# Hybrid decoder layer on eight cores: one parameter load, a fuller opening, mid-group transposes, later x tiles, and another split of the PSUM banks

## The chip, the cores and the metric

The kernel runs on the 8 cores of one Trainium2 chip. Each core computes one of the 8 batch elements (2048 tokens of 2048 features); the cores share the memory, but exchange nothing. The metric is the device time of the slowest core in microseconds (us). In the texts PE is TensorE (matmuls), DVE is VectorE, ACT is ScalarE, POOL is GpSimd (here it issues the weight loads), and SP is SyncE (it issues all other transfers).

## What is computed

The reference, cut to what matters:

```python
h = rmsnorm(x, attn_norm_w)
qa, ka, va, qs, ksw, vs = split(h @ w_in)         # 3*1024, 1024, 256, 256 columns
# group A, 8 heads: two 64-wide softmax maps each, causal, ALiBi
a = softmax(q0 k0^T/8 - slope*dist) - lam * softmax(q1 k1^T/8 - slope*dist)
oa = rmsnorm(a @ va, subln_w) * (1 - lambda_init)
# group B: 16 query heads over 4 kv heads, window of 128, a learned sink per head in the softmax
ob = softmax([qs ksw^T/8 - slope*dist, sink])[..., :-1] @ vs
x = x + concat(oa, ob) @ w_out
h = rmsnorm(x, ffn_norm_w)
x = x + (silu(h @ w_gate) * (h @ w_up)) @ w_down   # 5632 wide
out = rmsnorm(x, final_norm_w)
```

## The kernel before

Everything is kept transposed: features on the 128 partitions (16 tiles, index d or k), tokens along the free axis in four groups of 512 (index tg). A class `Plan` writes one list of steps by a fixed recipe, and each engine's program walks that list and issues its own part of each step; so the order on every engine is that of the list. A "group" (`Dense`) is one accumulation in one PSUM bank: 16 matmuls of 128x512 for q, k (attention projections), o (output projection), g, u, d (FFN); 32 matmuls of 128x256 for v.

Opening (`Plan.build`, first loop). Per token group tg: step x (SP has loaded four quarters of x, 1 MB each; ACT squares 16 tiles, DVE scales them to bf16 as hT and adds the squares up: `prepare`, L951), then on PE the q group, S (the sum of squares over partitions, L805), the k group, B (the reciprocal root spread to all partitions, L814), and two v groups. The evictions ("ev") of a token group's six banks come after the next x step: q and k by DVE (L974), v by ACT (L879). ACT can square for the next tile only once it has emptied B (L929). Only V for units 0 and 1 is made here. Four small loads of parameters stand on SP around the first x tile, and the constants made of them stand ahead of every step on DVE and ACT.

Attention. There are 16 units: heads 7 to 2 of group A (units 0 to 5), eight pairs of window heads (units 6 to 13), heads 1 and 0 of group A (units 14, 15). A unit has four jobs (one per tg), a job has items. An item is two score matmuls (one for each map or head, L755), two exps by ACT into pT (L848, which frees the score banks), a mask by DVE where needed (L1009, L1013), and, LAG = 2 items later, the value matmuls (L781). Units 0 to 4 have 36 items each, unit 5 has 32, a window unit has 8, units 14 and 15 have 19 and 12: 307. While unit s runs, PE fills in, between the items, the projections of unit s+1: `run_jobs` (L260) spreads their cost evenly over the items, less a reserve of 12 matmuls (6 in window units) that goes ahead of the first values of each job (`pv`, L286). The v groups of the next V set, where `VSET` has one for unit s+1, are filler too: in units 1, 3 and 5 (and in unit 13).

PSUM has 8 banks. During attention groups and transposes take banks 0 and 1 in turn, scores rotate over banks 2, 3, 4, and values use 5, 6, 7. When a job's last values are done, step f1 on DVE divides by the softmax sums and frees banks 5 to 7 (`diff_output`, L1017), and in the same step makes the head's squares (L1039 to L1043); POOL takes the root; f2 normalises into obf (L1067). PE transposes obf (L796) ahead of the next group that begins, and ACT copies it to OB.

Weights come in pieces of 0.5 MB (bf16) through 5 slots; POOL loads the piece r+5 once the last group that reads piece r is done.

Output projection. First half (tg 0 and 1): the residual x is loaded into X2 by four transfers of 2 MB (step xa, L1254), each freeing a quarter of the tiles; its first groups are filler to the last attention job. Second half (`outproj_b`, L409): 32 groups; x tile n is loaded into one of 8 buffers XS, the eviction adds to it (L999), and SP stores it to x2s (step sq, L1270). Then comes the step xl:

```python
    self.step("xl", n + 8)                         # L426
    ...
    SP.wait_ge(s_xt[j % 8], 16 * (j // 8))         # second_half_x(j): the store of tile j - 8 has landed
    SP.wait_ge(s_sq, sq_at[(j - 8) // 2, 2 + j % 2])
    SP.dma_start(out=XS[:, j % 8, :], in_=xT[...]).then_inc(s_xl[j % 8], 16)   # L1240
```

SP works its steps off in order, so it issues nothing while it waits. The FFN follows in two halves of 1024 tokens; in its second half the outputs of the first are stored, and x2s is read back into X2 in four transfers (step xr).

Of the kernel before, what the change touches and what calls it, by code (L numbers as in the profile page):

```python
# [31 lines left out]
VSET = {0: 0, 2: 1, 4: 2, 6: 4, 14: 3}  # L32
# [115 lines left out]
class Plan:  # L148


    def __init__(self):
# [5 lines left out]
        self.piece_last = []  # L157
        self.empty = {"q": 0, "k": 0, "v": 0, "x2": 0, "g": 0, "u": 0}
# [15 lines left out]
    def piece(self, *p):  # L174
        self.pieces.append(p)
        self.piece_last.append(-1)
        return len(self.pieces) - 1
# [40 lines left out]
    def release(self, n):  # L218

        for r in self.groups[n].pieces:  # L220
            if r in self.final and self.final[r] == id(self.groups[n]):
                self.step("ld", r + NSLOT)
# [8 lines left out]
    def fill(self, cost):  # L231

        self.owed += cost
        while self.rest and self.owed >= 0.5:
            grp = self.rest[0]
            if self.done == 0:
                while self.transposes:
                    self.step("tr", self.transposes.pop(0), self.bank())
                self.current = self.begin(grp)
            k = min(grp.count - self.done, max(1, int(self.owed / grp.cost + 0.5)))  # L240
            self.step("mm", self.current, self.done, self.done + k)
            self.owed -= k * grp.cost
            self.done += k
            if self.done == grp.count:
# [4 lines left out]
                self.after_group()  # L249

# [9 lines left out]
    def run_jobs(self, jobs, reserve):  # L260
# [12 lines left out]
        for its in lists:  # L273
            for it in its:
# [9 lines left out]
                self.fill(each / 2)  # L284

    def pv(self, i, boundary):  # L286
# [3 lines left out]
        if self.items[i].last:  # L290
            j = self.items[i].job
            self.step("f1", j)
            self.due.append([1, j])

    def later(self):
        for d in list(self.due):
            d[0] -= 1
            if d[0] < 0:
# [3 lines left out]
                self.transposes.append(d[1])  # L302

    def drain(self, last_masks=True):
# [4 lines left out]
        for i in range(n - LAG, n):  # L309
            self.fill(3)  # L310
            self.later()
            self.pv(i, 6)
        for _ in range(3):
# [4 lines left out]
    def build(self):  # L318
# [4 lines left out]
        for tg in range(4):  # L323
            self.step("x", tg)
            if tg == 0:
                first = self.projections([0])
                for grp in first:
                    for r in grp.pieces:
                        self.final[r] = id(grp)
                for r in range(NSLOT):  # L330
                    self.step("ld", r)
            else:
                for n in waiting:
                    self.step("ev", n)
            q, k = first[tg], first[4 + tg]
            v = first[8 + 2 * tg:10 + 2 * tg]
            waiting = [self.whole(q, False)]
            self.step("S", tg, self.bank())
            waiting.append(self.whole(k, False))
            self.step("B", tg, self.bank())  # L340
            waiting += [self.whole(x, False) for x in v]
        for n in waiting:
# [991 lines left out]
```

## Times and profile before

| | |
|---|---|
| Three runs shown | 3428.53, 3586.67, 3111.75 us (median 3428.53) |
| The profiled execution's own time | 3107.51 us |
| Its span, slowest core (core 6) | 3106.3 us |
| Spans of the eight cores | 3095.4 to 3106.3 us |
| Mean granted clock of PE | 0.98 of 2.4 GHz |
| Busy on core 6: PE, DVE, ACT, POOL | 2866.7, 863.1, 677.1, 238.4 us |
| HBM read and written | 413.37 MB, 25.17 MB |

The profile is one execution of the program, and its times are from the span's start. "Busy" is the time in which an engine works on an instruction; "idle <- X" is the time that it stood before an instruction, and what ended it. Lines such as L736 are those of the kernel before. On core 6 some 285 of 16364 matmul records are missing, nearly all of them inside dense stretches.

### The profile page before, as it was taken

What the parts mean: (1) busy time and instruction counts of PE and PEld (TensorE: products, weight loads), DVE (VectorE), ACT (ScalarE), POOL (GpSimd) and SP (SyncE); (2) the same over time, 40 slices, a digit from 0 to 9 for tenths busy, and PEclk for the clock granted to TensorE, in tenths of its full rate; (3) what the DMA queues carried; (4) which work ended last, traced back from release to release, by engine and by line L of the source; (5) the groups of instructions that cost most, each with busy time, mean ns of one, the idle gap of its engine ahead of it and who ended that gap; (6) DMA issues with size and microseconds to landing.
All of it is one profiled execution on the core that took longest, in us unless ns stands there. A gap on an engine that the chain in (4) does not pass through costs nothing.

```text
span 3106.3 us, 43155 instructions; the slowest of 8 cores (3095.4 to 3106.3 us)
## 1 busy us (share of the span) xinstructions
PE 2866.7 (92%) x16079; PEld 1404.7 (45%) x16364; DVE 863.1 (28%) x1895; ACT 677.1 (22%) x1205; POOL 238.4 (8%) x419
## 2 busy tenths in 40 slices
PE   3799998988877897899999999999999999999997
PEld 1446464634543443444444444444444444444443
DVE  3542424254333352221211121114221200120025
ACT  2466666544342111100000000012000000000011
POOL 0000000000000010000000000000000000000011
PEclk9899999999998998899999999999999999999998
DMA  7311111111105566564444444445794444444468
GB/s 199 74 23 24 19 25 18 22 28 22 28 15 149 95 134 147 140 136 72 78 77 79 72 77 77 80 70 80 156 211 77 78 76 75 77 78 76 75 108 198
DMA packets 89801, 259.94 MB, mean 84 GB/s; under 512 B 8960, under 2 KB 9216, under 8 KB 89600
## 3 DMA queue, kind: packets, MB, share of 16 engines
q0 software_dynamic: 51264, 181.43, 36.4%
q1 hardware_dynamic: 38336, 75.74, 7.9%
q8 instruction: 138, 2.26, 0.3%
q14 instruction: 63, 0.52, 0.1%
HBM read 413.37 MB, written 25.17 MB: 141 GB/s over the span
## 4 chain that ended last, share of the span: by engine, by line
PE 83%; DVE 6%; DMA 6%; issue 3%; ACT 1%; SPq 1%; DVEq 0%; POOL 0%; ACTq 0%; another core or an unknown queue 0%; POOLq 0%
PE ps L736 72%; DMA x2s<-XS 4%; PE ps L730 4%; PE ps L781 3%; PE ps L755 3%; DVE acc_in L949 1%; ACT pT L848 1%; DVE Q L974 1%; DVE ost L1035 1%; SPq L1245 0%; DMA sublnbc<-subln_w 0%; DMA X<-xT 0%; PE ps L805 0%; DVE obf L1058 0%; DMA wr<-wd 0%
## 5 line engine op out<-in xcount | busy, mean ns | idle before, releaser
L736 PE MATMUL ps<-OB,wr 128*128 128x512 bf16 x6521 | 1442.9, 381 | 24.6 <-DVE XS L999 10.7
L736 PEld LDWEIGHTS ps<-OB,wr 128*128 128x128 bf16 x6656 | 652.0, 98 | 808.0 <-issue 32.6
L736 PE MATMUL ps<-act,wr 128*128 128x512 bf16 x2758 | 606.2, 379 | 3.4 <-DMA wr<-wd 0.4
L736 PE MATMUL ps<-hT,wr 128*128 128x512 bf16 x1572 | 448.4, 396 | 133.6 <-DVE hT L956 62.0
L848 ACT ACTIVATE pT<-ps,bias 128x512 bf16<-128x512 f32 (+3 forms) x662 | 377.7, 629 | 338.7 <-PE ps L755 334.8
L885 ACT ACTIVATE sg<-ps 128x512 f32<-128x512 f32 x176 | 105.0, 597 | 1510.3 <-PE ps L736 1510.3
L736 PEld LDWEIGHTS ps<-act,wr 128*128 128x128 bf16 x2816 | 275.0, 98 | 333.0 <-issue 1.3
L983 DVE TENSOR_TENSOR act<-sg,ps 128x512 bf16<-128x512 f32 x176 | 121.0, 688 | 1045.1 <-PE ps L736 1045.1
L999 DVE TENSOR_TENSOR X<-ps,X 128x512 f32<-128x512 f32 x224 | 154.9, 692 | 516.0 <-PE ps L736 502.6
L736 PEld LDWEIGHTS ps<-hT,wr 128*128 128x128 bf16 x1664 | 148.5, 100 | 296.3 <-issue 196.8
L730 PE MATMUL ps<-wr,hT 128*128 128x256 bf16 x1280 | 161.3, 273 | 4.1 <-DVE K L974 2.5
L781 PE MATMUL ps<-Vd,pT 128*128 128x130 bf16 x1806 | 145.4, 223 | 3.7 <-DVE ost L1035 2.1
L781 PEld LDWEIGHTS ps<-Vd,pT 128*128 128x128 bf16 x1806 | 125.1, 99 | 37.4 <-issue 7.8
L730 PEld LDWEIGHTS ps<-wr,hT 128*128 128x128 bf16 x1280 | 117.4, 98 | 28.2 <-issue 15.2
L755 PE MATMUL ps<-Q,K 64*128 64x128 bf16 (+3 forms) x1198 | 118.1, 274 | 9.7 <-ACT pT L848 5.7
L864 ACT ACTIVATE sqr<-X 128x512 f32<-128x512 f32 x90 | 56.7, 630 | 234.3 <-DVE X L999 234.3
L1185 POOL DMA_DIRECT2D wr<-wd x112 | 59.3, 529 | 584.4 <-PE ps L736 575.8
L755 PEld LDWEIGHTS ps<-Q,K 64*128 64x128 bf16 x1198 | 43.1, 95 | 107.5 <-issue 107.4
L1185 POOL DMA_DIRECT2D wr<-wu x88 | 46.4, 528 | 565.0 <-PE ps L736 565.0
L1185 POOL DMA_DIRECT2D wr<-wg x88 | 46.6, 529 | 551.7 <-PE ps L736 542.7
L949 DVE TENSOR_TENSOR rbc<-rbc,sqr 128x512 f32<-128x512 f32 x120 | 81.8, 682 | 1.4 <-ACT sqr L864 1.4
L1013 DVE TENSOR_TENSOR pT<-pT,maskC 128x256 bf16<-128x256 bf16 x96 | 25.7, 289 | 179.5 <-ACT pT L848 179.5
(81 smaller groups left out, 911.1 us busy)
## 6 DMA issues: line engine op xcount, KB each, us to landing
wr<-wg POOLq DMA_DIRECT2D x88, 512.0 KB, 5.1
wr<-wu POOLq DMA_DIRECT2D x88, 512.0 KB, 5.1
wr<-wd POOLq DMA_DIRECT2D x64, 480.0 KB, 5.0
wr<-wd POOLq DMA_DIRECT2D x48, 448.0 KB, 6.1
stage<-xT SPq DMA_DIRECT2D x16, 1024.0 KB, 16.1
wr<-wo POOLq DMA_DIRECT2D x32, 512.0 KB, 5.9
out<-X SPq DMA_DIRECT2D x64, 256.0 KB, 10.1
wr<-wi POOLq DMA_DIRECT2D x26, 512.0 KB, 6.5
```

Of the source, the lines that this page charges most:

```text
L730: ins = PE.matmul(out=ps[:, grp.bank, j * 256:(j + 1) * 256], lhsT=hT[:, k, t:t + 128], rhs=w[:, k % 8 * 256:(k % 8 + 1) * 256], start=(i ...
L736: ins = PE.matmul(out=ps[:, grp.bank, :], lhsT=w[:, i * 128:(i + 1) * 128], rhs=rhs[:, i, c:c + GT], start=(i == 0), stop=(i == grp.count ...
L755: ins = PE.matmul(out=ps[:, score_bank(i, m), col:col + nq * 128], lhsT=Kb[KBUF[n]][r, kt * 128:(kt + 1) * 128], rhs=Qb[n % 2][r, c:c + nq ...
L781: ins = PE.matmul(out=ps[:, b, c:c + w], lhsT=pT[:, i % 3, m, col:col + 128], rhs=v, start=b not in st["opened"], stop=last_of[it.job, q] ...
L848: ACT.activation(out=pT[:, i % 3, m, col:col + nc_], in_=ps[:, score_bank(i, m), col:col + nc_], func=AF.Exp, scale=0.125, bias=bias[:, b[ ...
L864: ACT.activation(out=dst, in_=src, func=AF.Square).then_inc(s_sq, 1)
L885: ACT.activation(out=sg[:, (grp.seq - 1) % 2, :], in_=ps[:, grp.bank, :], func=AF.Silu).then_inc(s_sil, 1)
L949: DVE.tensor_tensor(out=acc, in0=acc, in1=src, op=ALU.add).then_inc(s_ac, 1)
L974: DVE.tensor_tensor(out=dst[:, grp.tg * GT:(grp.tg + 1) * GT], in0=src, in1=rbc[:, grp.tg, :], op=ALU.mult).then_inc(s_qke, 1)
L983: DVE.tensor_tensor(out=act[:, f, grp.tg % 2 * GT:(grp.tg % 2 + 1) * GT], in0=sg[:, (grp.seq - 1) % 2, :], in1=src, op=ALU.mult).then_inc( ...
L999: DVE.tensor_tensor(out=dst, in0=src, in1=dst, op=ALU.add).then_inc(s_x2, 1)
L1185: POOL.dma_start(out=wr[:, r % NSLOT, 0:n], in_=src).then_inc(s_w[r % NSLOT], 16)
```

## The change

1. **Parameters.** The four small loads become one of 128 x 448 floats, first on SP's queue. The constants made of them move from ahead of all steps to behind x tile 0 on DVE and ACT.
2. **Opening.** `opening` takes the place of the loop. V for units 2 and 3 is made here as well (four v groups per token group; `VSET` loses its entries for units 0 and 2), so a sixth weight piece is needed at once; it lies in `wx`, in the memory of Q buffer 1. For tg 0, q and k run side by side, a matmul each per k tile. B comes behind the first v group. A step x is cut in two halves of 8 tiles, and the evictions of the token group before stand between them.
3. **Banks.** `banks = [0, 1, 4]` for projections and transposes in attention; scores have banks 2 and 3, one for each map.
4. **Transposes** are put inside a group, after half or three quarters of its matmuls, once an item has passed since f2.
5. **f1b.** The head's squares (and POOL's root) leave f1 and come after the next piece of filler.
6. **Loads.** Step xa is 16 transfers of 0.5 MB with a semaphore each, and xr is 16 transfers, each behind its own two stores. Step xl loads tile n+5 from n = 3 on.

```diff
-VSET = {0: 0, 2: 1, 4: 2, 6: 4, 14: 3}
+VSET = {4: 2, 6: 4, 14: 3}
...
-                while self.transposes:
-                    self.step("tr", self.transposes.pop(0), self.bank())
                 self.current = self.begin(grp)
+                self.turned = 0
             k = min(grp.count - self.done, max(1, int(self.owed / grp.cost + 0.5)))
+            ripe = [t for t in self.transposes if t[0] > 0]
+            if ripe and self.turned < 2:
+                at = grp.count * (2 + self.turned) // 4
+                if self.done < at:
+                    k = min(k, at - self.done)
+                else:
+                    self.transposes.remove(ripe[0])
+                    self.step("tr", ripe[0][1], self.other_bank(grp.bank))
+                    self.turned += 1
...
-        self.banks, self.turn = [0, 1], 0
+        self.half_done = []
+        self.opening()
+        self.banks, self.turn = [0, 1, 4], 0
...
+            gv = [Dense("v", a, 2 * tg + i, v[a], 2 * a, count=32, cost=0.5) for a in range(2) for i in range(2)]
...
+            self.step("x", tg, 0)
+            for n in waiting:
+                self.step("ev", n)
+            self.step("x", tg, 1)
+            waiting = [self.begin(gq), self.begin(gk)]
+            if tg == 0:
+                for i in range(NK):
+                    for n in waiting:
+                        self.step("mm", n, i, i + 1)
+                self.step("S", tg, self.bank())
+            else:
+                self.step("mm", waiting[0], 0, NK)
+                self.release(waiting[0])
+                self.step("S", tg, self.bank())
+                self.step("mm", waiting[1], 0, NK)
+                self.release(waiting[1])
+            waiting.append(self.whole(gv[0], False))
+            self.step("B", tg, self.bank())
+            waiting += [self.whole(x, False) for x in gv[1:]]
...
-            self.step("xl", n + 8)
+            if n >= 3:
+                self.step("xl", n + 5)
...
     def score_bank(i, m):
-        return 2 + (2 * i + m) % 3
+        return 2 + m
...
             ins.then_inc(s_fr, 1)
+
+        def head_squares(j):
             DVE.wait_ge(s_fr, j + 1)
...
-        SP.dma_start(out=nw[:], in_=nws.rearrange("p (a k) -> p a k", a=3)).then_inc(s_nw, 16)
+        SP.dma_start(out=par[:], in_=params).then_inc(s_par, 16)
         x_load(0)
-        SP.dma_start(out=lam4[:].rearrange("p a b -> p (a b)"), in_=lams.partition_broadcast(128)).then_inc(s_par, 16)
-        SP.dma_start(out=sinkbc[:], in_=sinks.partition_broadcast(128)).then_inc(s_par, 16)
-        SP.dma_start(out=sublnbc[:], in_=subln_w.partition_broadcast(128)).then_inc(s_par, 16)
...
-                for q in range(4):
-                    SP.dma_start(out=X2[:, 4 * q:4 * q + 4, :],
-                                 in_=xT_k[:, 4 * q:4 * q + 4, 0:1024]).then_inc(s_xa[q], 16)
+                for d in range(NK):
+                    SP.dma_start(out=X2[:, d, :], in_=xT[d * 128:(d + 1) * 128, 0:1024]).then_inc(s_xa[d], 16)
```

Three places of the order. First ACT in the opening, from its first instruction to the end of x tile 1. Before (lsm and sinkp are constants, L864 squares, L929 empties B, L879 empties v into Vd):

```order
L896 ACTIVATE lsm<-lsm 128x2
L899 ACTIVATE sinkp<-Td,sinkbc 128x1 x16
L864 ACTIVATE acc_in_60<-stage_45 128x512
L864 ACTIVATE sq_in<-stage_45 128x512 x15
L929 ACTIVATE rbc<-ps 128x512
L864 ACTIVATE acc_in_61<-stage_46 128x512
L864 ACTIVATE sq_in<-stage_46 128x512 x15
L879 ACTIVATE Vd_52<-ps,rst 128x2x128 x4
```

Of the change (its line numbers are its own: L919 squares, L988 empties B, L934 empties v):

```order
L919 ACTIVATE acc_in_60<-stage_45 128x512
L919 ACTIVATE sq_in<-stage_45 128x512 x15
L952 ACTIVATE lsm<-lsm 128x2
L955 ACTIVATE sinkp<-Td,par 128x1 x16
L988 ACTIVATE rbc<-ps 128x512
L919 ACTIVATE acc_in_61<-stage_46 128x512
L919 ACTIVATE sq_in<-stage_46 128x512 x7
L934 ACTIVATE Vd_52<-ps,rst 128x2x128 x4
L934 ACTIVATE Vd_53<-ps,rst 128x2x128 x4
L919 ACTIVATE sq_in<-stage_46 128x512 x8
```

The constants moved behind tile 0, and eight copies of v now stand in the middle of tile 1's squares where four stood behind them.

Second, PE in the window units, from one job's scores to the next transpose (L736 or L791 is the filler, L755 or L810 scores, L796 or L851 the transposes of obf, L781 or L836 values). Before:

```order
L755 MATMUL ps<-Q_49,K_50 128x128 x8
L796 MATMUL ps<-ident,obf 128x128 x4
L736 MATMUL ps<-hT,wr 128x512 x9
L781 MATMUL ps<-Vs,pT 128x66 x8
L736 MATMUL ps<-hT,wr 128x512 x2
L755 MATMUL ps<-Q_49,K_50 128x128 x6
```

Of the change:

```order
L810 MATMUL ps<-Q_49,K_50 128x128 x8
L791 MATMUL ps<-hT,wr 128x512 x8
L851 MATMUL ps<-ident,obf 128x128 x4
L791 MATMUL ps<-hT,wr 128x512
L836 MATMUL ps<-Vs,pT 128x66 x8
L791 MATMUL ps<-hT,wr 128x512 x2
L810 MATMUL ps<-Q_49,K_50 128x128 x6
```

The transposes moved from ahead of the group's first matmul to behind its eighth. Counted over the list from the end of the opening to step xb, 62 of 140 groups started in the bank that the group just before them had used, and now 1 of 132 does.

Third, SP in the second half of the output projection (XS<-xT is a load of a tile, x2s<-XS a store). Before:

```order
L1240 DMA XS<-xT 128x512 x8
L1270 DMA x2s<-XS 128x512
L1240 DMA XS<-xT 128x512
L1270 DMA x2s<-XS 128x512
L1240 DMA XS<-xT 128x512
```

Of the change:

```order
L1310 DMA XS<-xT 128x512 x8
L1336 DMA x2s<-XS 128x512 x4
L1310 DMA XS<-xT 128x512
L1336 DMA x2s<-XS 128x512
L1310 DMA XS<-xT 128x512
```

The ninth load now follows four stores instead of one, and it reads into the buffer that the first of those stores emptied.

## Rows read from the trace of the kernel before

**Rows 1.** The page: its first line and its list of DMA queues.
```profile
span 3106.3 us, 43155 instructions; the slowest of 8 cores (3095.4 to 3106.3 us)
...
q0 software_dynamic: 51264, 181.43, 36.4%
q1 hardware_dynamic: 38336, 75.74, 7.9%
```

**Rows 2.** Waits of PE: engine line, waited for: total us, times, longest.
```profile
PE ps L736 <- DVE hT L956: 62.0, 35, 45.0
PE ps L736 <- DVE Q L974: 54.2, 34, 4.5
...
PE ps L736 <- DVE K L974: 10.8, 11, 4.0
...
PE ps L755 <- ACT pT L848: 5.7, 20, 0.9
```

**Rows 3.** Windows: stretch, length, busy PE PEld DVE ACT POOL, PEclk, DMA share, GB/s.
```profile
149.00:212.00 63.00, 58.44 (x480) 30.59 (x487) 23.59 (x73) 46.71 (x85) 4.68 (x6) 1.00 0.16 26
212.00:306.00 94.00, 89.80 (x773) 55.92 (x779) 31.29 (x100) 55.85 (x108) 7.02 (x9) 1.00 0.11 19
306.00:367.00 61.00, 55.81 (x465) 29.65 (x472) 27.25 (x85) 43.91 (x79) 4.76 (x5) 1.00 0.16 27
...
892.00:960.00 68.00, 46.52 (x411) 25.88 (x415) 31.43 (x98) 27.13 (x45) 5.86 (x7) 0.85 0.05 9
...
1096.00:1200.00 104.00, 103.45 (x490) 49.27 (x498) 50.09 (x78) 15.35 (x25) 10.02 (x17) 1.00 0.70 146
1200.00:1300.00 100.00, 65.01 (x287) 30.52 (x290) 23.52 (x37) 12.62 (x20) 6.32 (x10) 0.83 0.58 136
```

**Rows 4.** The chain in order of time, dense matmuls: start, us, what.
```profile
1280.97 10.74 PE ps L736 x49
```

**Rows 5.** DMA issues 3.1 to 3.8 us: KB each, us to landing.
```profile
stage<-xT SPq DMA_DIRECT2D x1, 1024.0 KB, 31.1
```

**Rows 6.** Timeline of the opening: start, us, engine line, out<-in, idle before.
```profile
3.84 15.48 SPq L1245 DMA_DIRECT2D lam<-lams  x1
...
38.77 0.23 DVE L1095 TENSOR_TENSOR lam<-lam 128x64 f32<-128x64 f32 x1 [38.77 <-DMA sublnbc<-subln_w]
...
44.37 1.28 DVE L956 TENSOR_SCALAR hT<-stage,nw 128x512 bf16<-128x512 f32 x3 [2.55 <-ACT sinkp L899]
...
60.16 1.84 PE L805 MATMUL ps<-ones,acc_in 128*128 128x1 f32 x8 [0.81 <-DVE acc_in L949]
...
82.72 1.55 ACT L879 ACTIVATE Vd<-ps,rst 128x256 bf16<-128x256 f32 x4
```

**Rows 7.** The chain in order of time, S(3) and the last v groups.
```profile
133.71 1.84 PE ps L805 x8
...
142.84 6.99 PE ps L730 x64
```

**Rows 8.** Timeline in unit 2: a group that waits for its bank.
```profile
317.25 1.02 PE L736 MATMUL ps<-hT,wr 128*128 128x512 bf16 x4 [2.40 <-DVE Q L974]
```

**Rows 9.** Timeline in unit 2: scores of two items, exps of the first.
```profile
318.87 0.39 PE L755 MATMUL ps<-Q,K 64*128 64x512 bf16 x2
...
319.36 1.26 ACT L848 ACTIVATE pT<-ps,bias 128x512 bf16<-128x512 f32 x2 [3.82 <-PE ps L755]
...
320.40 0.39 PE L755 MATMUL ps<-Q,K 64*128 64x512 bf16 x2
```

**Rows 10.** Timeline, the first evictions of the output projection on DVE.
```profile
974.41 1.29 DVE L999 TENSOR_TENSOR X<-ps,X 128x512 f32<-128x512 f32 x2 [13.40 <-DMA X<-xT]
```

**Rows 11.** Instructions on XS: count, ns min/median/max, first to last start.
```profile
L1240 SPq DMA_DIRECT2D XS<-xT x24: 327/328/332, 1104.8 to 1248.1; - x24
```

**Rows 12.** The chain in order of time, second half of the output projection.
```profile
1197.86 6.31 DMA x2s<-XS
1204.29 0.33 SPq L1240
```

## What I predict, and from what

> **What bounds the kernel now.** First the page: the span is 3106.3 us [rows 1]. TensorE (PE) is what has to be kept busy, so I read whom it waits for [rows 2], then the windows by stage [rows 3], to place the waits. The reader is to see three places. (a) The opening, until x tile 0 is there and while each further tile is squared and summed: 62.0 us on hT. (b) Attention, 149 to 1000 us: 54.2 and 10.8 us on evictions of a projection's bank (Q, K). (c) The end of the output projection: 35 us of idle in 1200 to 1300. Where nothing holds it, a 128x512 matmul takes 10.74/49 = 0.219 us and a group of 16 takes 3.5 [rows 4]. The FFN's PE work, from about 1260 us on, stays as it is.
>
> **Opening.** The last quarter of x tile 0, issued by 3.2 us, took 31.1 us to land [rows 5], so it was there at 34.3. VectorE (DVE) however began at 38.77, when the last small parameter had landed, which SP could issue only behind one of 15.48 us; it reached x at 44.37, and its 16 k tiles took to 60.16, where S(0) starts: 1.0 us each [rows 6]. Now one load of 0.23 MB stands in front of x. A sixth weight piece is in flight with it: queue 0 took 36.4% of 3106 us for 181.43 MB [rows 1], 6.23 us per MB, so 3.3 us for 0.524 MB. The last quarter of x then lands at 35 to 37.5, its four k tiles and the last addition take 5, and S(0) comes at 42: 18 us earlier (16 to 20). The constants now stand between S(0) and its use. They took 38.77 to 44.37, some 5.5 us; PE meanwhile has S (1.84) and one v group (3.5). At most 1 us of wait.
> Then tiles get dearer. PE goes S, k, B, v; 64 v matmuls took 6.99 us, a group 3.5 [rows 7]. B now stands behind one v group: +3.6 per tile. ScalarE (ACT) empties four v groups in the middle of the next tile: about 10 us after B it has squared 8 tiles, PE's other three v groups (10.5) are just done, and it has 8 activations of 0.39 us ([rows 6]: 1.55 for 4), 3.1 us in which the chain of additions stands; with the wait for the last of them about 4.5. So the period of 24.5 us ((133.71 - 60.16)/3) becomes 32.5. In tile 0 k runs beside q, which gives 5 back, less the wait for the constants. +4, +8, +8 = +20. After S(3) come k, v, B and three v groups, 22.5 us instead of 16.1 (133.71 to 149.83): +6. Opening: -18 + 20 + 6 = **+8** (-2 to +15).
> In return the 8 v groups of units 2 and 3 leave unit 1's attention. Unit 1 with v took 94 us, unit 2 without 61 [rows 3]; with the boundary a little uncertain (unit 0, without, took 63): **-32** (-28, if only 8 x 3.5 counts, to -33). PE was busy for 89.80 of the 94.
>
> **Banks for projections.** Before, 62 of 140 groups in the small ring start in the bank that the group just before filled, because a transpose took the other one. The group's first matmul waits until DVE has emptied it, behind what DVE has to do first: 2.40 us at 317.25 [rows 8]. Now 1 of 132 does: three banks rotate and the transpose stands inside a group. Worth: Q 54.2 + K 10.8 = 65 [rows 2]. But from 892 to 960, units 14 and 15, PE is busy for only 46.52 of 68 us [rows 3]: the chain score, exp, mask, value, output is itself near the bound there. I put about 15 of the 65 there and take half of them: **-57** (-28 to -66). Moving the head's squares behind an eviction (f1b) costs nothing: the same DVE instructions, and their reader, the transpose, comes later than before. In that stretch the granted clock was 0.85, so some 30% of it at 1.2 instead of 2.4 GHz, after gaps: about 14 us of matmuls cost 7 too many. Half of that comes back: **-4** (0 to -8).
>
> **Banks for scores.** With three banks the second score of item i+1 needs the first exp of item i; with two, the second exp, 0.63 us later. At 318.87 a score starts, its two exps run 319.36 to 320.62, so the next item's second score may start at 320.7, 1.85 after; that item's scores came after 1.53 us [rows 9]. In stretches without v the mean pace is (61 - 4 x 2.6)/36 = 1.4 us per item (2.6: the 12 filler matmuls kept for each job's end). Followed at a pace of 1.35: item 1 waits 0.3 and its exps end earlier relative to PE, item 2 does not wait, item 3 waits 0.2; 1.52 in the mean, and at 1.4 some 0.12 per item. Tight are units 0, 1 (now without v), 2 and 4: 144 items x 0.12 = 17, less 1 for waits already there: **+16**. From below +3, if only each job's first items wait; from above the whole 1.85 - 1.4 at all 144, +65. I take the one followed, since it is built from both engines' rows. Units with v have (94 - 10)/36 = 2.3 us per item, window units more: no wait.
>
> **Loads of x for the output projection.** DVE waited 13.40 us for the first 2 MB tile [rows 10]; PE could go on for two groups, 7 us, so some 6 reached it. In pieces of 0.5 MB the first lands before PE's first group ends: **-5** (-3 to -10, as a mask stood behind DVE's wait). The Trainium skill (DMA: Bandwidth & Descriptors, Bandwidth) says to batch transfers to 1 MiB or more, and gives 32% of peak for 64 KB against 78% for 1 MB. Only the first tile is waited for here, the last is wanted over 100 us later; by rule or by rows the sum is the same.
>
> **Later x tiles.** In the second half SP stores tile n, then for load n+8 waits for that very store: it landed after 6.31 us, and the load's issue followed [rows 12]. 24 loads took 1104.8 to 1248.1 [rows 11], 6.2 us each, where PE takes 3.5. PE runs ahead and then stands: 35 us of idle in 1200 to 1300, clock 0.83 [rows 3]. Now load n+5 waits for the store of tile n-3, 10.5 us old against 6.3: no wait. The last sum needs one eviction, square and addition, 2 us after its group, and PE has two FFN groups (7 us). DVE was busy for 50.09 of 104 us at 6.2 us per tile; were all of it per tile, 89 of 104 at 3.5: no bound. So -35, 2 left for stray waits, and 3 for matmuls and a sum at 1.2 GHz behind the gap: **-36** (-10 to -40). DMA demand rises: half a weight piece, 1.64 us, and two transfers of 0.262 MB. Queue 1 took 7.9% of 3106 for 75.74 MB [rows 1], so 0.85 us each: 3.3 of 3.5 us, 95%; hence the lower bound. Reloading X2 tile by tile in ffn(1) makes SP wait for each pair of stores; at some 10 us a pair that is 160 us, and the first reader comes 60 groups, 210 us, in: 0.
>
> **Sum.** 8 - 32 - 57 - 4 + 16 - 5 - 36 = -110. The profiled execution took 3107.5 (span 3106.3): **2998 us**, -3.5%. The three runs shown have a median of 3428.5 and a lowest of 3111.75; the profiled one lies with the lowest, and my number is for such runs. About 2% is what a measurement of this kernel tells from no change.
>
> **Rivals.**
> *The output projection becomes DMA-bound.* At 95% demand loads land late and PE still stands; 10 of 36 are won: 2998 + 26 = 3024. For it: a share of 0.70 from 1096 to 1200 although SP moved a tile only every 6.2 us [rows 3]. Against: 32 stores and 24 loads (48 us) and 16 pieces (52) make 100 of 112 us, and pieces are issued five ahead. 12%. By the skill's size rule above, 0.25 MB transfers run well below the 1 MB rate, which would make this rival likelier; queue 1's 308 GB/s speaks against it.
> *The third bank gives half.* Transposes share the ring; where DVE is late by more than a group, PE waits as before: 57 becomes 28, 3026. For: PE's gaps at units 14 and 15. Against: the count, 62 to 1. 15%.
> *Two score banks bind fully.* +65 instead of +16: 3047, within 2%. For: ACT is busy for 46.71 of 63 us in unit 0 [rows 3]. Against: ACT gains on PE after each wait. 8%.
> *Slower.* The same place, with ACT a whole exp late at each of the 307 items, as if its evictions and copies always stood in front: 307 x 0.63 = +193 instead of +16: 3175. At 0.41 us per item (126/307) it would cancel the gain. Against: items beside v or in windows come 2.3 us or more apart. 3%.
> *More is won.* The opening at full clock (-8), units 14 and 15 rid of their gaps (-20): 2970. 15%.
>
> **Chances and range.** The forecast itself has 47% (own range 2980 to 3015). Faster by over 2% (below 3045): 47 + 12 + 15 + 15 = 89%; within 2%: 8%; slower: 3%. The range, 2965 to 3045, holds all but the two score-bank cases (11%) and some mixtures.
>
> **What would show it.** S(0) at 42, a tile period of 32 us, first scores at 157; unit 1 as short as unit 2, 62 to 66 us; waits on Q and K below 15 us in sum; scores waiting on pT 15 to 25 us (now 5.7 [rows 2]); the gap after the output projection gone and SP's loads 3.5 us apart. I am wrong if scores wait for over 60 us, if XS tiles are still waited for, or if the opening ends after 165.

## The result, and the profile after

The changed kernel runs in 0.974 (95% interval 0.969 to 0.978) of the time before. Its profiled execution took 3028.0 us, the one before 3107.5: **-79.5 us, -2.6%**, where I had forecast -110 (2998 us). Of its four runs (3028.0, 3030.7, 3158.0, 3539.4 us; median 3094.3), as of those of every kernel here, some have the cores of a die at a lower clock and take longer, so the ratios leave them out, and I compare lowest times and traces.

The page of the changed kernel, first line and queues, beside [rows 1]:

```profile
span 3025.9 us, 43203 instructions; the slowest of 8 cores (3022.5 to 3025.9 us)
...
q0 software_dynamic: 51264, 181.43, 37.1%
q1 hardware_dynamic: 38288, 75.74, 8.1%
```

Waits of PE in it, beside [rows 2] (engine line, waited for: total us, times, longest):

```profile
PE ps L810 <- ACT pT L903: 71.8, 133, 1.4
PE ps L791 <- DVE hT L1015: 22.6, 21, 5.6
PE ps L791 <- DMA wr<-wi: 17.0, 2, 13.9
...
PE ps L810 <- DVE K L1034: 1.7, 1, 1.7
...
PE ps L791 <- DVE Q L1034: 1.3, 1, 1.3
```

The waits on evictions (Q 54.2, K 10.8) are gone. In their place stand 133 waits of scores for exps, 71.8 us; before they were 20, 5.7 us. (The trace of this core lacks some 290 of its 16364 matmul records; cores 0 and 5, whose traces are complete, show the same 133 waits with 67.8 and 67.7 us.) This is the line to follow.

Windows of it (stretch, length, PE busy, PEclk, DMA share, GB/s); the last two lines are the second half of the output projection and what follows, beside the last two of [rows 3]:

```profile
154.00:220.00 66.00, 52.10 (x390) 0.95 0.12 20
...
1060.00:1180.00 120.00, 119.37 (x566) 1.00 0.90 201
1180.00:1280.00 100.00, 99.53 (x468) 1.00 0.67 138
```

The 35 us of idle time behind the output projection are gone: PE is busy in 99.53 of 100 us. Unit 0 of the attention got worse: 52.10 of 66, where it was 58.44 of 63.

The chain in order of time, at a load of x and at the four sums of the opening (start, us, what), beside [rows 6, 7]:

```profile
2.52 32.46 DMA stage<-xT
...
44.10 1.02 PE ps L860 x8
...
70.98 1.84 PE ps L860 x8
...
102.15 1.83 PE ps L860 x8
...
133.10 1.84 PE ps L860 x8
```

The load is that of the third quarter of x tile 0. S(0) comes at 44.1, then periods of 26.9, 31.2 and 31.0 us.

Four kinds of row (instructions on one tile: count, ns min/median/max, first to last start) date the stages of any of these kernels: the score matmuls, the value matmuls on Vs, which only the window units 6 to 13 have, the loads of X, which SP issues when the attention's dense work is done, and the stores of x2s, of which the first follows the second half's first tile. Of the changed kernel, then of the one before:

```profile
L810 PE MATMUL ps<-Q,K x1198: 212/216/392, 154.6 to 958.2; 64*128 64x128 bf16 x130, 64*128 64x512 bf16 x53, 64*128 64x256 bf16 x10, 64*128 64x384 bf16 x7
L836 PE MATMUL ps<-Vs,pT x496: 190/193/197, 637.9 to 858.4; 128*128 128x66 bf16 x166
L1321 SPq DMA_DIRECT2D X<-xT x16: 341/622/4319, 925.9 to 952.4; - x16
...
L1336 SPq DMA_DIRECT2D x2s<-XS x32: 319/320/669, 1059.5 to 1169.9; - x32
```

```profile
L755 PE MATMUL ps<-Q,K x1198: 212/227/607, 149.8 to 999.2; 64*128 64x128 bf16 x130, 64*128 64x512 bf16 x53, 64*128 64x256 bf16 x10, 64*128 64x384 bf16 x7
L781 PE MATMUL ps<-Vs,pT x496: 190/193/198, 620.7 to 874.7; 128*128 128x66 bf16 x166
L1254 SPq DMA_DIRECT2D X<-xT x4: 368/508/8192, 959.2 to 960.8; - x4
...
L1270 SPq DMA_DIRECT2D x2s<-XS x32: 319/386/1466, 1100.6 to 1253.2; - x32
```

So before: opening 149.8; units 0 to 5 470.9 (to 620.7); units 6 to 13 254.0; the rest 84.5. After: 154.6; 483.3; 220.5; 67.5. Attention as a whole went from 809.4 to 771.3 us, -38.1. My terms for it (-32, -57, -4, +16) made -77. Units 0 to 5 are 12 us *longer*, although 8 v groups and all waits on evictions left them.

S(6), the sum after the output projection's second half, in the chain of the changed kernel, then of the one before:

```profile
1175.94 0.79 PE ps L860 x8
```

```profile
1254.93 1.84 PE ps L805 x8
```

So from the X loads to the first store of x2s (the first half) it takes 133.6 us, not 141.4: -7.8. From there to S(6) 116.4, not 154.3: -37.9. From S(6) to the end of the span nothing changed: 1850.0 and 1851.4.

### The profile page after: what moved, and what is told of

It is laid out like the page before. It is cut to its first block, busy times and chain, and to the rows that moved or that the text cites. A ratio compares the mean times of both kernels' runs of the same rounds, so it can differ in the third digit from the quotient of the medians.

```text
span 3025.8 us, 43492 instructions; the slowest of 8 cores (3022.5 to 3025.9 us)
## 1 busy us (share of the span) xinstructions
PE 2871.6 (95%) x16364; PEld 1401.2 (46%) x16364; DVE 863.5 (29%) x1895; ACT 680.8 (23%) x1205; POOL 239.2 (8%) x419
## 4 chain that ended last, share of the span: by engine, by line
PE 89%; issue 4%; ACT 4%; DVE 2%; DMA 2%; POOL 0%; DVEq 0%; SPq 0%; ACTq 0%; POOLq 0%
PE ps L791 77%; PE ps L785 5%; PE ps L810 4%; ACT pT L903 3%; PE ps L836 2%; DMA stage<-xT 1%; DVE acc_in L1008 1%; PE ps L851 0%; DMA wr<-wd 0%; PE ps L860 0%; PE ps L869 0%; DVE X L1153 0%; DVE obf L1129 0%; ACT sq_in L919 0%; DVE ost L1095 0%
## 5 line engine op out<-in xcount | busy, mean ns | idle before, releaser
L791 PE MATMUL ps<-OB,wr 128*128 128x512 bf16 x6656 | 1443.7, 380 | 0.5 <-ACT OB L947 0.5
L791 PEld LDWEIGHTS ps<-OB,wr 128*128 128x128 bf16 x6656 | 651.9, 98 | 784.1 <-issue 4.9
L791 PE MATMUL ps<-act,wr 128*128 128x512 bf16 x2816 | 609.6, 379 | 1.6 <-DMA wr<-wd 1.6
L791 PE MATMUL ps<-hT,wr 128*128 128x512 bf16 x1664 | 473.3, 391 | 41.8 <-DVE hT L1015 24.1
L791 PEld LDWEIGHTS ps<-act,wr 128*128 128x128 bf16 x2816 | 275.3, 98 | 334.1 <-issue 3.0
L791 PEld LDWEIGHTS ps<-hT,wr 128*128 128x128 bf16 x1664 | 147.4, 99 | 203.2 <-issue 103.4
L810 PE MATMUL ps<-Q,K 64*128 64x128 bf16 (+3 forms) x1198 | 117.2, 270 | 71.6 <-ACT pT L903 67.8
L785 PE MATMUL ps<-wr,hT 128*128 128x256 bf16 x1152 | 145.6, 275 | 0.0
L836 PE MATMUL ps<-Vd,pT 128*128 128x130 bf16 x1806 | 142.3, 220 | 3.3 <-DVE ost L1095 2.6
L836 PEld LDWEIGHTS ps<-Vd,pT 128*128 128x128 bf16 x1806 | 122.4, 98 | 38.6 <-issue 7.1
L810 PEld LDWEIGHTS ps<-Q,K 64*128 64x128 bf16 x1198 | 46.2, 94 | 175.6 <-issue 175.5
L785 PEld LDWEIGHTS ps<-wr,hT 128*128 128x128 bf16 x1152 | 108.2, 99 | 20.6 <-issue 7.0
L919 ACT ACTIVATE sqr<-X 128x512 f32<-128x512 f32 x90 | 56.8, 631 | 231.3 <-DVE X L1059 231.3
```

What stands on the lines that cost most here:

```text
L785: ins = PE.matmul(out=ps[:, grp.bank, j * 256:(j + 1) * 256], lhsT=hT[:, k, t:t + 128], rhs=w[:, k % 8 * 256:(k % 8 + 1) * 256], start=(i ...
L791: ins = PE.matmul(out=ps[:, grp.bank, :], lhsT=w[:, i * 128:(i + 1) * 128], rhs=rhs[:, i, c:c + GT], start=(i == 0), stop=(i == grp.count ...
L810: ins = PE.matmul(out=ps[:, score_bank(i, m), col:col + nq * 128], lhsT=Kb[KBUF[n]][r, kt * 128:(kt + 1) * 128], rhs=Qb[n % 2][r, c:c + nq ...
L836: ins = PE.matmul(out=ps[:, b, c:c + w], lhsT=pT[:, i % 3, m, col:col + 128], rhs=v, start=b not in st["opened"], stop=last_of[it.job, q] ...
L919: ACT.activation(out=dst, in_=src, func=AF.Square).then_inc(s_sq, 1)
```

## The experiments

All are named by label. "Attention" is always the time from the first score to the issue of the X loads, split as above.

**The wait for both score banks.** In the changed kernel's timeline in unit 0 (PE's scores, ACT's exps):

```profile
165.91 0.39 PE L810 MATMUL ps<-Q,K 64*128 64x512 bf16 x2
166.39 1.26 ACT L903 ACTIVATE pT<-ps,bias 128x512 bf16<-128x512 f32 x2 [5.98 <-PE ps L810]
167.80 0.39 PE L810 MATMUL ps<-Q,K 64*128 64x512 bf16 x2 [0.51 <-ACT pT L903]
168.27 1.26 ACT L903 ACTIVATE pT<-ps,bias 128x512 bf16<-128x512 f32 x2 [0.61 <-PE ps L810]
169.68 0.39 PE L810 MATMUL ps<-Q,K 64*128 64x512 bf16 x2 [0.94 <-ACT pT L903]
```

Exps end at 167.65, the next scores start at 167.80, their exps at 168.27. PE waits for ACT and ACT for PE in each of these items: a period of 1.88 us = 1.26 (two exps) + 0.15 + 0.47. The code says why: `scores` takes both banks, and so waits for both exps, before it issues the first of the two matmuls. I had let each score wait for its own bank. e1 makes the kernel do what I had assumed:

```diff
-            for m in range(2):
-                take(score_bank(i, m), s_exp, exp_end[i][m])
             for x, (kt, q0, nq, col) in enumerate(it.mms):
                 for m in range(2):
+                    if x == 0:
+                        take(score_bank(i, m), s_exp, exp_end[i][m])
```

> The changed kernel, with one edit: PE waits for the bank of the first map's scores, issues them, and only then waits for the bank of the second map's, where the changed kernel waits for both banks and then issues both. Theory A (the order of the two waits costs the time): the first score is out while ACT still works on the second exp, so ACT no longer stands for 0.6 us before each item; waits of the scores on pT fall from 71.8 us to 15 to 30 (the prediction's hand model, 0.12 us an item, 17 us), and the time from 3028 to 2975 to 2990. Theory B (two banks bind in any order, since PE stands in the second wait anyway and the two scores no longer overlap): waits stay over 50 us and the time within 15 us of 3028.

e2 gives the scores their third bank back, which leaves two for projections:

```diff
-        self.banks, self.turn = [0, 1, 4], 0
+        self.banks, self.turn = [0, 1], 0
...
-        return 2 + m
+        return 2 + (2 * i + m) % 3
```

> The changed kernel with the banks of before: two for projections and transposes, three in rotation for scores; mid-group transposes, f1b, the opening and the loads stay. Theory A (the score wait is all that two score banks cost, and what removed the waits for projection banks was the place of the transposes, not the third bank): waits of scores on pT back to about 6 us, waits on Q and K stay below 10 us, because a group never starts in the bank of the one just before; time 2960 to 2970. Theory B (the third projection bank removed those waits): Q and K waits come back to 30 us or more; time 2985 or above.

e1: 0.966 of before (0.965 to 0.968), lowest 3002.0 us, 26 less than the changed kernel; attention 745.3 us (458.9, 220.2, 66.2). Its first expectation had the waits (15 to 30 us) right and the time (2975 to 2990) wrong; the second had neither. e2: 0.954 (0.952 to 0.956), lowest 2963.7, 64 less; attention 704.9 (419.4, 223.0, 62.5). PE's wait for exps in the two traces:

```profile
PE ps L810 <- ACT pT L903: 21.5, 73, 0.9
```

```profile
PE ps L810 <- ACT pT L903: 4.3, 16, 0.9
...
PE ps L851 <- DVE Q L1034: 0.3, 1, 0.3
```

How close items come where next to nothing holds them, in e2's timeline:

```profile
165.29 0.39 PE L810 MATMUL ps<-Q,K 64*128 64x512 bf16 x2
...
166.60 0.39 PE L810 MATMUL ps<-Q,K 64*128 64x512 bf16 x2 [0.15 <-ACT pT L903]
```

So in the changed kernel the bank split costs 66.4 us of attention (771.3 - 704.9): 26.0 because each item waits for both exps before its first score, 40.4 that stay when each score waits for its own bank. Units 0 to 5 carry 63.9 of it (483.3 - 419.4), the window units nothing (220.5 and 223.0). e2 also shows that two banks are enough for projections: the waits on Q and K do not come back.

How those 40.4 come about, in e1's timeline:

```profile
167.04 0.39 PE L810 MATMUL ps<-Q,K 64*128 64x512 bf16 x2
...
168.36 0.38 PE L810 MATMUL ps<-Q,K 64*128 64x512 bf16 x1
168.94 0.37 PE L810 MATMUL ps<-Q,K 64*128 64x512 bf16 x1 [0.20 <-ACT pT L903]
...
170.00 0.61 PE L810 MATMUL ps<-Q,K 64*128 64x512 bf16 x2
```

Unhindered, the two scores of an item start together (0.39 us for both, at 167.04). The next item's first score starts 1.32 us later, its second 0.58 after that, 1.90 after 167.04; it holds up all that stands behind it on PE, and in the item after it the pair takes 0.61. Through unit 0 the spacing of the items goes on like this, in turn 1.3 to 1.5 and 1.9 to 2.1 us, where in e2 it is mostly 1.3 to 1.5 throughout.

A point on reading: e1's waits fell by 50.3 us, its time only by 26. Where the second matmul of a pair starts late, but while the first still runs, the view counts the delay as busy time of the group. The 64x512 scores of e1, then of the changed kernel (busy us, mean ns, idle before):

```profile
L810 PE MATMUL ps<-Q,K 64*128 64x512 bf16 x316 | 81.1, 383 | 6.9 <-ACT pT L903 6.8
```

```profile
L810 PE MATMUL ps<-Q,K 64*128 64x512 bf16 x316 | 61.8, 382 | 42.0 <-ACT pT L903 41.0
```

The same 316 matmuls with the same mean are "busy" for 19.3 us more. Such waits show only in the sum.

**Each part alone.** e3 and e4 put one part each into the kernel before: the later x tiles, and the split of the banks.

```diff
-            self.step("xl", n + 8)
+            if n >= 3:
+                self.step("xl", n + 5)
```

> The kernel before with one edit: load n+5 from n = 3 on instead of load n+8. Both theories on the attention stretch say the same; this one sizes the term by itself. If the term is what the prediction said: -36 us (3071 to 3075), the gap of 35 us between 1200 and 1300 gone. If part of it hung on the other edits: less than -25 us.

```diff
-        self.banks, self.turn = [0, 1], 0
+        self.banks, self.turn = [0, 1, 4], 0
...
-        return 2 + (2 * i + m) % 3
+        return 2 + m
```

> The kernel before with the bank split alone: [0, 1, 4] for projections and transposes, 2 and 3 for scores; transposes stay ahead of the groups, V stays in units 1, 3 and 5. No group then starts in the bank of the one just before it. Theory A (two score banks cost what a closed chain score, two exps, score costs, 1.87 us an item, wherever the filler is thin; here in units 0, 2 and 4, 104 to 108 items): score waits of 45 to 60 us against Q and K waits of 65 us removed: within 20 us of the kernel before, 3090 to 3112. Theory B (score waits in the changed kernel come from unit 1, which lost its filler, and from the later transposes): score waits below 25 us, 3060 to 3075.

e3: 0.988 (0.986 to 0.990), lowest 3067.0 against 3106.4 on that chip: -39, as forecast (-36). PE in the second half of the output projection and behind it:

```profile
1100.00:1220.00 120.00, 120.00 (x578) 1.00 0.88 203
1220.00:1320.00 100.00, 100.00 (x477) 1.00 0.62 137
```

e4: 0.991 (0.990 to 0.993), -27. Attention 784.6, by parts 502.1, 217.5, 65.0: units 0 to 5 are 31.2 longer than before, the rest 56.0 shorter. The waits on Q and K (65.0) fell to about 1, those on exps rose to 55.7. Its runs took 3077 to 3081 us, and neither of my two expectations (3090 to 3112, 3060 to 3075) held them: the split buys and costs at the same time, in different places.

e5 puts only the transposes inside the groups, and e6 takes only the fuller opening, the single parameter load and the x loads in sixteenths. The core of e5:

```diff
             if self.done == 0:
-                while self.transposes:
-                    self.step("tr", self.transposes.pop(0), self.bank())
                 self.current = self.begin(grp)
+                self.turned = 0
             k = min(grp.count - self.done, max(1, int(self.owed / grp.cost + 0.5)))
+            ripe = [t for t in self.transposes if t[0] > 0]
+            if ripe and self.turned < 2:
+                at = grp.count * (2 + self.turned) // 4
+                if self.done < at:
+                    k = min(k, at - self.done)
+                else:
+                    self.transposes.remove(ripe[0])
+                    self.step("tr", ripe[0][1], self.other_bank(grp.bank))
+                    self.turned += 1
```

> The kernel before with one part of the change: the transposes stand inside a dense group, in the other bank of the ring, instead of between two groups. The ring keeps its two banks, the scores their three. Theory A (the place of the transposes alone removes the waits on evictions, the third projection bank adds nothing): waits on Q and K fall from 65 us to below 5, scores wait for pT as before (5.7 us), and the gaps' clock comes back: 3107 - 65 - 7 = about 3035 (3025 to 3045). Theory B (the third bank is needed too, because DVE is late by more than one group): half of the waits stay, 3065 to 3080, above all from 700 to 960 us.

In e6 the change's other parts are put back as they were before; of the diff its core is, against the changed kernel:

```diff
-        self.banks, self.turn = [0, 1, 4], 0
+        self.banks, self.turn = [0, 1], 0
...
-            if n >= 3:
-                self.step("xl", n + 5)
+            self.step("xl", n + 8)
...
-            ripe = [t for t in self.transposes if t[0] > 0]
```

> The kernel before with one load of parameters, the fuller opening (two v sets for unit 0) and the x loads in sixteenths; transposes, banks, the place of the head's squares and the order of the x tiles in the second half are those of before. The prediction's own terms: opening -18 + 20 + 6 = +8, v out of unit 1's attention -32, x loads -5: 3107 - 29 = 3078. Rival: the traces of before and after put the first scores 4.9 us later (not 8), and unit 1's stretch may keep waits on evictions that v work had covered: then less than 32 is won, 3085 to 3095.

e5: 0.976 (0.974 to 0.979), lowest 3035.1 against 3107.6: -72. Attention 731.3 (445.6, 223.0, 62.7), -78.1. With the old two banks the waits on evictions are as good as gone. With the transposes inside the groups the third bank is not needed; e4 shows that without them it removes the same waits. e6: 0.992 (0.990 to 0.994), lowest 3081.3: -26 against a forecast of -29; attention 784.5 (444.9, 255.5, 84.1), -24.9, all of it in units 0 to 5.

**Do the parts add?** e9 is e5 with the split of e4; e10 is the changed kernel with the eighth bank left unused.

```diff
-        self.banks, self.turn = [0, 1, 4], 0
+        self.banks, self.turn = [0, 1], 0
```

> The kernel before with mid-group transposes and the change's bank split together (two score banks, three for projections). Alone, the transposes gave -74 us (e5_only_mid) and the split -27 (e4_only_banks), and both remove the same 65 us of waits on Q and K. Theory A (the split costs 66 us of score waits wherever the pace is free, and its gain of 65 is there only while the transposes don't take it first): -74 + 60 to 68, so 3107 - 6 to -14 = 3093 to 3101, scores waiting on pT for over 60 us. Theory B (the gains add): 3107 - 74 - 27 = 3006.

> The changed kernel (3028 us) with two banks for projections instead of three, and still two for scores: the eighth bank stays unused. Theory A (the third projection bank brings nothing once the transposes stand inside a group): 3026 to 3031, waits on Q and K below 5 us. Theory B (it carries part of the gain): 3045 to 3060, with the waits on Q and K back.

e9: 0.991 (0.989 to 0.993). That is e4's ratio again: behind the split, the mid-group transposes add next to nothing. The X loads in e9 (its first score is at 150.9), then PE's wait for exps:

```profile
L1270 SPq DMA_DIRECT2D X<-xT x4: 368/508/10194, 933.2 to 934.7; - x4
```

```profile
PE ps L771 <- ACT pT L864: 56.8, 104, 1.4
```

Attention 782.3 (495.5, 220.2, 66.6) against 731.3 in e5: in the presence of the transposes, the split costs 51.0 us and gives nothing. I had expected -6 to -14 us and waits of over 60 us. Measured are -28 us on that chip (lowest 3087.7, where the kernel before ran in 3116 to 3118) and 56.8 us of waits: the mechanism is the first theory's, its price was put too high. The gains do not add.

e10: 0.978 (0.976 to 0.980), lowest 3045.2 on a chip where the kernel before took 3115.9, so 71 less there against 80 for the change. By its time it missed what I expected of it (3026 to 3031) and lies in the rival's range (3045 to 3060). But on that chip cores 4 to 7 ran at a lower clock, 0.979 to 0.984, and took 3035.3 to 3044.9 us; cores 0 to 3, at 0.986 to 0.990 as in the changed kernel's run (0.988 to 0.990), took 3019.6 to 3027.6 against its 3022.5 to 3025.9. Attention on core 0 took 772.8 us (155.4 to 928.2) against 771.3, and PE's waits are those of the changed kernel:

```profile
PE ps L810 <- ACT pT L903: 71.9, 133, 1.4
...
PE ps L810 <- DVE K L1034: 1.6, 1, 1.6
```

The third projection bank is worth at most 1.5 us.

**Two small steps of mine.** On e2, e7 loads x for the output projection in four transfers again, and e11 puts the head's squares back behind its output.

```diff
-                for d in range(NK):
-                    SP.dma_start(out=X2[:, d, :], in_=xT[d * 128:(d + 1) * 128, 0:1024]).then_inc(s_xa[d], 16)
+                for q in range(4):
+                    SP.dma_start(out=X2[:, 4 * q:4 * q + 4, :],
+                                 in_=xT_k[:, 4 * q:4 * q + 4, 0:1024]).then_inc(s_xa[4 * q], 16)
```

> The changed kernel with three score banks (2963.7 us, label e2_three_score_banks), and x for the output projection loaded in 4 transfers of 2 MB again instead of 16 of 0.5 MB. The prediction's step (-5 us, down to -10): 2968 to 2973, with a DVE wait of 10 us or more for X at the first tile. Rival: the load is issued early enough in this kernel that nothing waits on it: 2963 to 2965.

```diff
             self.step("f1", j)
-            self.half_done.append(j)
+            self.step("f1b", j)
```

> The changed kernel with three score banks (2963.7 us), with the head's squares (three DVE instructions, 1.5 us) again directly behind the head's output instead of half a step later. The prediction's step (their place costs and gives nothing): 2961 to 2967. Rival (they delay the eviction of the group just ended, and PE now runs so close to DVE that it waits): 2970 or more, with waits on Q above 5 us.

e7: lowest 2971.8 against 2963.7, +8 (first half 145.0 us against 134.3), with this wait of PE:

```profile
PE ps L791 <- DVE X L1059: 9.9, 1, 9.9
```

e11: 0.957 (0.955 to 0.958), lowest 2979.6, which is not the 2961 to 2967 that I expected but the rival's 2970 or more. It ran on e10's chip, where cores 4 to 7 (clock 0.980 to 0.983) took 2975.5 to 2978.1 us and cores 0 to 3 (0.987 to 0.989) 2959.5 to 2963.5, against 2958.2 to 2962.8 in e2. Attention took 704.7 against 704.9 and the waits on Q are 0.3, where the rival needed over 5: the place of the squares costs nothing that shows.

**An opening that goes on from there.** In the changed kernel 8 pieces of 1.0 us, and the sum, stand between the v groups and the next S. e8, on e2, prepares 12 pieces ahead of the evictions and 4 behind:

```diff
-                for k in range(8 * s[2], 8 * s[2] + 8):
+                for k in (range(12, 16) if s[2] else range(12)):
```

> The changed kernel with three score banks (2963.7 us), and in the opening 12 of the next tile's 16 k pieces prepared ahead of the evictions of this tile, 4 behind them, instead of 8 and 8. In the changed kernel's trace 8 pieces of 1.0 us and the last sum stand between the end of the v groups and the next S (61.7 to 70.98). Theory A (this chain sets the period of 31 us): S comes 2 to 4 us earlier in each of the tiles 1 to 3, in sum 6 to 12 us: 2952 to 2958. Theory B (the first pieces are themselves late, and the evictions behind them hold the banks): S moves by less than 1 us a tile, or later, 2961 to 2970.

The sums S(1) to S(3) in e8, then in e2:

```profile
69.33 1.02 PE ps L860 x8
97.61 1.35 PE ps L860 x8
125.86 1.02 PE ps L860 x8
```

```profile
70.49 1.84 PE ps L860 x8
102.75 1.84 PE ps L860 x8
134.25 1.84 PE ps L860 x8
```

The period falls from 31.9 to 28.3 us, S(3) comes 8.4 earlier. The lowest time is 2953.3 us against 2963.7; two others of its runs took 2977.5 and 2978.9. The ratio, 0.955 (0.950 to 0.961), does not tell it from e2's. So e2 beats both kernels, by 4.6% and by 64 us; e8's further 10 us is seen in the lowest time and in the trace, and not settled by the ratio.

## Why the prediction was right or wrong

All in us; "attention" and its parts as dated above:

| term | forecast | measured | from |
|---|---|---|---|
| opening, to the first scores | +8 | +4.8 | 149.8 to 154.6 |
| v out of unit 1 | -32 | -26.4 | attention e5 to e2, 731.3 to 704.9 |
| projection waits and the clock behind them | -61 | -78.1 | attention before to e5 |
| score banks | +16 | **+66.4** | attention e2 to after |
| X loads | -5 | -7.8 | first half; in e7 it is 10.7 longer |
| later x tiles | -36 | -37.9 | second half; e3 has 39 |
| sum | -110 | -79.0 | before S(6); spans differ by 80.4 |

The three terms of attention are measured along one way, from before through e5 and e2 to after, and depend on it: the split costs 51.0 with v still in unit 1 (e5 to e9), and 66.4 without.

**The step that failed** is "Followed at a pace of 1.35: ... at 1.4 some 0.12 per item". Over the 212 items of units 0 to 5 the split costs 63.9, or 0.30 each; laid on the 144 that I had called tight, 0.44. Two things are wrong in it, besides its pace. First, the step assumed that each score waits for its own bank. In the code each item waits for both, which alone is worth 26.0 (e1). The rows of before did not show it, with a third bank there; the lines of `scores` did. Second, even where each score does wait for its own bank (e1), the price is 40.4, not 16. The step began with "item 1 waits 0.3", but its own rows give more: the next second score may start 1.85 after the first item's, so at a pace of 1.35 it waits 0.5. A pair of scores starts together, as its 0.39 us in [rows 9] show, so there is no stagger to take off. e1 shows 0.58 at such an item, and spacings to match at every other one. Followed anew with 0.45 at every other item, the pace of 1.4 gives some 0.22 per item and 32 us on the 144 (an estimate from these rows). What is left may be the pace: in e2 two items' scores stand 1.31 apart between the jobs' changes (165.29 and 166.60 above), not 1.4, because the matmuls kept for a job's change leave less than the mean between the other items. How much of the 40.4 belongs to it no run shows, as none varies the spacing.

I had the case as a rival, *two score banks bind fully*, at +65 and 8%. Its price was right to 2 us and its chance far too low. What I held against it, that ACT gains on PE after each wait, does not hold in the timeline of the changed kernel, where after each wait of PE ACT waits as well (0.61 us). Its time, 3047, was not reached, because the other terms gave some 20 more. That they did, and that the total missed by 31 and not by 50, is luck.

**Right in kind, wrong about its cause: the waits of projections.** They did vanish, and more came back than the 65 us that the rows show: 78.1. I had credited both at once ("three banks rotate and the transpose stands inside a group"). Either suffices: e5 and e10 show that the transpose's place needs no third bank, and e4 that a third bank alone brings the same waits down to about 1. A transpose between two groups takes the turn of the other bank, and so sends the next group into the bank just filled; one inside a group does not. And I had taken off half of what lies in units 14 and 15, as bounded by the chain of score, exp and mask. In e5 the stretch behind the window units went from 84.5 to 62.7, by more than all of the waits on Q and K that the trace of before has there (19.6 for filler). Units 0 to 5 gained 25.3 in e5 against some 13 of such waits; what the other 12 were no run separates.

**v out of unit 1**: -26.4, below even my lower end of 28 (8 groups of 3.5). Why it is less stays open: I tried nothing that splits it.

**Opening**: S(0) at 44.1 (forecast 42). The step "its four k tiles and the last addition take 5" missed a link: the third quarter of x landed only at 35.0, so eight pieces of 1.0 us, those of the third and the fourth quarter, stand between it and S(0). Then periods of 26.9, 31.2, 31.0 (forecast 28.5 and twice 32.5) and a tail of 21.5 (22.5). The errors, +2.1 up to S(0) and -5.4 behind it, partly cancel.

**X loads and later x tiles** came out near what was worked out. The rival of a DMA-bound output projection did not come: the DMA share rose to 0.90 from 0.70, close to my 95% demand, and PE stayed busy for 119.37 of 120 us. The Trainium skill (DMA: Bandwidth & Descriptors, Bandwidth) says to batch transfers to 1 MiB or more. Here the sixteenths of 0.5 MB won over four transfers of 2 MB (e7: +8, with a wait of 9.9 us for the first tile): what is waited for is the first tile, and it came sooner in the smaller piece.

**What would show it**, as it stood: waits on Q and K below 15 (3.0), the gap gone, SP's loads 3.5 apart (3.6 in the mean of the last 24), the opening over before 165 (154.6): seen. Unit 1 is as short as unit 2, but from one unit's first exp to the next one's both take 75.9 us, not 62 to 66 (61.0 in e2), and scores wait for 71.8 us, not 15 to 25. "I am wrong if scores wait for over 60 us" named the failed step.

## What to carry to other kernels

Moving a PSUM bank from one ring to another has two prices, and each needs its own experiment: here the gain of the ring that got the bank (65 us of waits) could be had for nothing by placing the transposes, and the loss of the ring that gave it was 51 to 66. When a double buffer is cut to two, read in the code which waits stand ahead of the first instruction that refills it: a producer that waits for all its banks before it fills one turns two buffers into a ping-pong, and its period is the time of the consumer and of two hand-overs (1.88 us here, of which 0.62 are the hand-overs). To wait for each bank just ahead of its own matmul won back 26 of the 66 us, the third score bank all of them. Work such a case with the shortest spacing of the items, not with the mean of the stage, and go on by hand until the pattern repeats.

## What the runs showed of the hardware

The hand-over between PE and ACT costs 0.15 us from the end of the exps to the next score's start, and 0.47 from the first score's start to the exp's (the two scores together take 0.39): 0.6 us of the 1.88 us period, a third, in which ACT does nothing. The two score matmuls of a pair, 383 ns each in the mean, take 0.39 us together: they run side by side. 16 DMA engines at a mean share of 0.88 in e3, at 203 GB/s with weights and x tiles together, held up no matmul for 120 us (120.00 busy): a busy share near one on the DMA side was no warning in itself. The margin is thin, though: in e2 ten evictions waited for their x tile, 28.3 us in sum, and PE for none of them.
